# Indexer and score matmuls as 64x64 quarters of the array, value products of two key blocks together

### Which function is being tuned?

```
D_MODEL = 1024; BATCH = 8; SEQ = 2048
N_HEADS = 8; N_KV_HEADS = 2; HEAD_DIM = 64
IDX_HEADS = 8; IDX_DIM = 64; TOPK_MAX = 256; Q_BLOCK = 128
D_FF = 4 * D_MODEL
...
    def one_block(args):
        qb, qib, wib, blk = args
        t = blk * Q_BLOCK + jnp.arange(Q_BLOCK)
        logits = jnp.einsum("bqhd,bsd->bqhs", qib, ki).astype(jnp.float32)
        score = jnp.einsum("bqh,bqhs->bqs", wib.astype(jnp.float32),
                           jax.nn.relu(logits)) * idx_scale
        causal = key_pos[None, :] <= t[:, None]
        score = jnp.where(causal[None], score, -jnp.inf)
        _, sel = lax.top_k(score, k_sel)
        ...
        att = jnp.einsum("bqgrd,bqkgd->bqgrk", qg, kg).astype(jnp.float32) * attn_scale
        att = jnp.where(valid[:, :, None, None, :], att, -jnp.inf)
        p = jax.nn.softmax(att, axis=-1).astype(vg.dtype)
        o = jnp.einsum("bqgrk,bqkgd->bqgrd", p, vg)
...
    mix = jnp.sum(g * proj, axis=2) @ w_o[l]
    h = layer_norm(ALPHA * x + mix, ln1_g[l], ln1_b[l])
    ff = jnp.square(jax.nn.relu(h @ w_up[l])) @ w_down[l]
    x = layer_norm(ALPHA * h + ff, ln2_g[l], ln2_b[l])
```

### What does the change do?

Logits (`ixa`), weighted sums (`ixb`) and scores (`sc`) are issued as 64x64 quarters: each former half-array matmul of logits and scores becomes two, of 64 output rows each. Two query blocks (2p and 2p+1) go through the indexer side by side; block 2p+1 has its two halves of 64 queries swapped, so that the sums of the two blocks use the four quarters between them (two diagonal, two off it), two banks at a time. The diagonal blocks shrink to 64 columns. The relu buffers hold four pairs of heads. Value products come for two key blocks at a time (`GROUP` 2), with six exponential buffers in place of four. The gate values have four buffers in place of two. The scheduler's durations, its banks and its shapes are set anew.

```
-RELUS = 8
+RELUS = 4
-RING = 4
-GROUP = 1
+RING = 6
+GROUP = 2
-IX = [(i, kc, h) for i in range(2, NT) for kc in range(n_kc(i)) for h in range(8)]
+IX = [(p, kc, hh) for p in range(1, PAIRS + 1) for kc in range(n_kc(2 * p)) for hh in range(4)]
...
+def slot(i, kc, hh):
+
+    return (2 * IX_AT[i // 2, kc, hh] + i % 2) % RELUS
+
+
+def ixb_before(i, kc, hh):
+
+    return ("ixb",) + before(IX, IX_AT[i // 2, kc, hh], RELUS // 2)
...
 def index_units(p):
 
-    units = []
-    for i in (2 * p, 2 * p + 1):
-        units.append(("dw", i))
-        for kc in range(n_kc(i)):
-            units += [("ixa", i, kc, hh) for hh in range(4)] + [("rl", i, kc, hh) for hh in range(4)] + [("ixb", i, kc, h) for h in range(8)] + [("ixe", i, kc)]
-        units.append(("range", i))
-    return units
+    tiles = (2 * p, 2 * p + 1)
+    units = [("dw", i) for i in tiles]
+    for kc in range(n_kc(2 * p)):
+        for kind in ("ixa", "rl"):
+            units += [(kind, i, kc, hh) for hh in range(4) for i in tiles]
+        units += [("ixb", p, kc, hh) for hh in range(4)] + [("ixe", i, kc) for i in tiles]
+    return units + [("range", i) for i in tiles]
...
 DMA_RATE = 0.18
 SAME_SHAPE = 20
-BANKS = {"sc": (0, 1, 2, 3), "ixl": (0, 1, 2, 3, 4), "acc": (4, 6, 7), "sacc": (5,)}
+BANKS = {"sc": (0, 1, 2, 3), "ixl": (0, 1, 2, 3), "acc": (4, 5, 6, 7), "sacc": (4, 5, 6, 7)}
...
-    return {"sc": "rows", "ixa": "rows", "pv": "columns"}.get(unit[0], "whole")
+    return {"sc": "quarters", "ixa": "quarters", "ixb": "quarters", "pv": "columns"}.get(unit[0], "whole")
...
-    k.sgs = [at((198 + 4 * i) * KB, "sgs%d" % i, [2, 512], F32) for i in range(2)]
+    k.sgs = [at(o * KB, "sgs%d" % i, [2, 512], F32) for i, o in enumerate((198, 202, 178, 66))]
...
             for e in range(2):
-                nc.tensor.matmul(banks[e].f32[:, 0:n], k.qiT[m % 2][64 * e:64 * e + 64, hh, (i_ % 4) * 128:(i_ % 4 + 1) * 128],
-                                 k.kiT2[64 * e:64 * e + 64, kc * 512:kc * 512 + n], start=True, stop=True).then_inc(*done.on(("ixl", i_, kc, 2 * hh + e)))
+                for c in range(2):
+                    q, to = (i_ % 4) * 128 + 64 * c, 64 * (c ^ i_ % 2)
+                    i = nc.tensor.matmul(banks[e].f32[to:to + 64, 0:n], k.qiT[m % 2][64 * e:64 * e + 64, hh, q:q + 64],
+                                         k.kiT2[64 * e:64 * e + 64, kc * 512:kc * 512 + n], start=True, stop=True)
+                i.then_inc(*done.on(("ixl", i_, kc, 2 * hh + e)))
             done.name(u)
         elif kind == "ixb":
-            _, i_, kc, h = u
-            n = ix_cols(i_, kc)
-            if h == 0:
-                bank(("sacc", i_, kc))
-            a = ("rl", i_, kc, h // 2)
-            pe.wait_ge(*pool.at(("dw", i_)))
-            pe.wait_ge(*by(a).at(a))
-            nc.tensor.matmul(ps.of(("sacc", i_, kc)).f32[:, 0:n], k.dw[i_ % 2][:, h, :], k.rtmp[:, IX_AT[i_, kc, h] % RELUS, 0:n],
-                             start=(h == 0), stop=(h == 7)).then_inc(*done.on(u))
+            _, pair, kc, hh = u
+            for t in range(2):
+                if hh == 0:
+                    bank(("sacc", 2 * pair + t, kc))
+                a = ("rl", 2 * pair + t, kc, hh)
+                pe.wait_ge(*by(a).at(a))
+                pe.wait_ge(*pool.at(("dw", 2 * pair + t)))
+            for e in range(2):
+                for t in range(2):
+                    n = ix_cols(2 * pair + t, kc)
+                    for r in range(2):
+                        to = 64 * (r ^ t)
+                        i = nc.tensor.matmul(ps.of(("sacc", 2 * pair + t, kc)).f32[to:to + 64, 0:n], k.dw[t][64 * r:64 * r + 64, 2 * hh + e, :],
+                                             k.rtmp[64 * r:64 * r + 64, slot(2 * pair + t, kc, hh), e, 0:n], start=(hh == 0 and e == 0), stop=(hh == 3 and e == 1))
+            i.then_inc(*done.on(u))
...
             for g in range(2):
-                nc.tensor.matmul(banks[g].f32[:, 0:n], k.kT[64 * g:64 * g + 64, j * 128:(j + 1) * 128], k.qT[m][64 * g:64 * g + 64, hp, c0:512],
-                                 start=True, stop=True).then_inc(*done.on(u + (g,)))
+                for c in range(2):
+                    i = nc.tensor.matmul(banks[g].f32[64 * c:64 * c + 64, 0:n], k.kT[64 * g:64 * g + 64, j * 128 + 64 * c:j * 128 + 64 * c + 64],
+                                         k.qT[m][64 * g:64 * g + 64, hp, c0:512], start=True, stop=True)
+                i.then_inc(*done.on(u + (g,)))
```

The scheduler's durations change with it, among them these:

```
 def mm(n):
-    return n / 2400 + 0.004
+    return n / 2400 + 0.005
 
 
 def act_us(n):
-    return 0.17 + n / 1200
+    return 0.09 + n / 1200
...
-        part("dve", dve_us(ix_cols(i, kc)) + 0.3, after, frees=[("sacc", i, kc)])
+        part("dve", dve_us(ix_cols(i, kc)) + (0.25 if kc == n_kc(i) - 1 else 0.02), after, frees=[("sacc", i, kc)])
...
-                    bank_free[self.bank[g]] = end + 0.1
-                    soonest = min(soonest, end + 0.1)
+                    bank_free[self.bank[g]] = end + 0.2
+                    soonest = min(soonest, end + 0.2)
...
-                    wait = end + lag + (0.0 if e == "pe" and f[0] == "pe" else 0.2)
+                    wait = end + lag + (0.0 if e == "pe" and f[0] == "pe" else 0.28)
```

More of the change, by code:

```diff
@@ L147, in ixa_all @@
 def ixa_all(m):
-    return [("ixa", i, kc, h // 2) for i, kc, h in IX if i // 4 == m and h % 2 == 0]
+    return [("ixa", 2 * p + t, kc, hh) for p, kc, hh in IX for t in range(2) if p // 2 == m]
 MERGE = [(dc, m) for m in range(4) for dc in range(NCH)]
@@ L383, in parts_of @@
         i = u[1]
-        part("pool", 1.92, [("dve", ("ki", i // 4)), ("pe", ("ixb", i - 2, n_kc(i - 2) - 1, 7) if i >= 4 else ("ixb", -1))])
+        part("pool", 1.0, [("dve", ("ki", i // 4)), ("pe", ("ixb", i // 2 - 1, n_kc(i - 2) - 1, 3) if i >= 4 else ("ixb", -1))])
     elif kind == "ixa":
@@ L387, in parts_of @@
         n, m = ix_cols(i, kc), i // 4
-        part("pe", mm(n) + 0.02, [("any", ("kit", kc)), ("any", ("qi", hh, m)), ("pe", ("ixb",) + before(IX, IX_AT[i, kc, 2 * hh + 1], RELUS))], take=[("ixl", i, kc, 2 * hh), ("ixl", i, kc, 2 * hh + 1)])
+        part("pe", mm(n) + 0.02, [("any", ("kit", kc)), ("any", ("qi", hh, m)), ("pe", ixb_before(i, kc, hh))], take=[("ixl", i, kc, 2 * hh), ("ixl", i, kc, 2 * hh + 1)])
     elif kind == "rl":
         _, i, kc, hh = u
-        after = [("pe", ("ixa", i, kc, hh))] + [("pe", ("ixb",) + before(IX, IX_AT[i, kc, 2 * hh + e], RELUS)) for e in range(2)]
-        part("any", evict_us(2 * ix_cols(i, kc)), after, frees=[("ixl", i, kc, 2 * hh), ("ixl", i, kc, 2 * hh + 1)])
+        part("any", evict_us(2 * ix_cols(i, kc)), [("pe", ("ixa", i, kc, hh)), ("pe", ixb_before(i, kc, hh))], frees=[("ixl", i, kc, 2 * hh), ("ixl", i, kc, 2 * hh + 1)])
     elif kind == "ixb":
[L394 to L398, removed]
+        _, pair, kc, hh = u
+        tiles = (2 * pair, 2 * pair + 1)
+        after = [("any", ("rl", i, kc, hh)) for i in tiles] + [("pool", ("dw", i)) for i in tiles]
+        if hh > 0:
+            after.append(("pe", ("ixb", pair, kc, hh - 1)))
+        part("pe", 2 * mm(ix_cols(2 * pair + 1, kc)) + 0.02, after, take=[("sacc", i, kc) for i in tiles] if hh == 0 else [])
     elif kind == "ixe":
         _, i, kc = u
-        after = [("pe", ("ixb", i, kc, 7))]
+        after = [("pe", ("ixb", i // 2, kc, 3))]
         if i >= 6:
@@ L413, in parts_of @@
             after += [("pe", ("mk", i - 2, j0)) for j0 in range(0, i - 1, 8)]
-        part("dve" if i % 2 else "act", 0.30 + n / (960 if i % 2 else 1200) + 0.1, after)
-        part("pool", 1.1 if it < NIT - 1 else 1.6, [("dve" if i % 2 else "act", u)])
+        part("dve" if i % 2 else "act", 0.15 + n / 960 if i % 2 else 0.30 + n / 1200, after)
+        part("pool", 1.2 if it < NIT - 1 else 1.7, [("dve" if i % 2 else "act", u)])
     elif kind == "mask":
@@ L428, in parts_of @@
         masked = [("any", ("mk", i, j0)) for i in range(max(2, 4 * m), 4 * m + 4) for j0 in range(0, i + 1, 8)]
-        part("dve", 0.2 + n / 960, [("act", u), ("dve", ("const",))] + masked)
+        part("dve", 0.12 + n / 960, [("act", u), ("dve", ("const",))] + masked)
         part("pe", mm(n) + 0.02, after, take=[u + (0,), u + (1,)])
@@ L440, in parts_of @@
         n = 4 * m + hp
-        part("dve", 1.8, [("pe", ("pv", m, hp, 4 * m + 4 - GROUP)), ("dve", ("ym", (n - 1) // 4, (n - 1) % 4))])
+        part("dve", 1.85, [("pe", ("pv", m, hp, 4 * m + 4 - GROUP)), ("dve", ("ym", (n - 1) // 4, (n - 1) % 4))])
     elif kind == "ym":
-        part("dve", 0.75, [("dve", ("dn",) + u[1:])], frees=[("acc",) + u[1:] + (g,) for g in range(2)])
+        part("dve", 0.62, [("dve", ("dn",) + u[1:])], frees=[("acc",) + u[1:] + (g,) for g in range(2)])
     elif kind == "cw":
@@ L450, in parts_of @@
         last, back = ((n - 1) // 4, (n - 1) % 4), ((n - 2) // 4, (n - 2) % 4)
```

(62 more changed lines are left out.)

41 lines of the change are left out of this document (22 added, 19 removed).

### What does the profiler show before the change?

How to read it: one execution, slowest core, us unless ns; L and a number is a source line. 1 busy time by engine, 2 the same in 40 slices (tenths; PEclk the granted TensorE clock), 3 DMA queues, 4 the chain that set the end, 5 groups by cost and what they waited for, 6 DMA issues and landing times.

```text
span 1187.5 us, 18960 instructions; the slowest of 8 cores (1176.5 to 1187.5 us)
## 1 busy us (share of the span) xinstructions
PE 1092.2 (92%) x5845; PEld 469.1 (40%) x5845; DVE 665.8 (56%) x1200; ACT 538.4 (45%) x734; POOL 341.1 (29%) x798
## 2 busy tenths in 40 slices
PE   4998878779999888999998799999999999999996
PEld 2444323224333333333333344444444444444442
DVE  1367657478467589777884879723422432243233
ACT  1468765787687844666540444520231023003200
POOL 6267655464143441000232675400000000000000
PEclk9999789789999979999999899999999999999998
DMA  9635779686375735302448585861342244124011
GB/s 144 100 55 71 90 102 148 141 126 150 100 161 142 149 83 133 100 18 99 150 157 272 194 264 214 289 243 71 107 172 78 89 143 159 71 71 178 1 36 54
DMA packets 33347, 152.07 MB, mean 128 GB/s; under 512 B 4960, under 2 KB 5216, under 8 KB 26976
## 3 DMA queue, kind: packets, MB, share of 16 engines
q1 hardware_dynamic: 26352, 115.57, 28.2%
q0 software_dynamic: 6896, 35.28, 20.7%
HBM read 152.55 MB, written 54.53 MB: 174 GB/s over the span
## 4 chain that ended last, share of the span: by engine, by line
PE 77%; issue 7%; DMA 5%; DVE 4%; POOL 4%; ACT 3%; DVEq 0%; POOLq 0%; ACTq 0%; SPq 0%
PE psum L832 39%; PE psum L989 19%; PE psum L927 6%; PE psum L894 4%; PE psum L912 3%; PE psum L963 3%; PE psum L883 2%; DMA g_scr<-sgs 2%; ACT ptile L1064 1%; DMA xr<-x 1%; DMA w_gs<-w_g 1%; DMA xT<-x_t 1%; POOL tk L1474 1%; POOL tk L1472 1%; DVE sgr L1374 1%
## 5 line engine op out<-in xcount | busy, mean ns | idle before, releaser
L832 PE MATMUL psum<-mT,wup 128*128 128x512 bf16 x1024 | 223.6, 379 | 0.4 <-ACT rt L1118 0.4
L989 PE MATMUL psum<-w_dn,upT 128*128 128x512 bf16 x1024 | 221.7, 379 | 0.0
L1064 ACT ACTIVATE ptile<-psum 128x1024 bf16<-128x1024 f32 (+3 forms) x160 | 135.5, 892 | 57.3 <-PE psum L912 57.2
L989 PEld LDWEIGHTS psum<-w_dn,upT 128*128 128x128 bf16 x1024 | 100.2, 98 | 120.8
L832 PEld LDWEIGHTS psum<-mT,wup 128*128 128x128 bf16 x1024 | 99.7, 98 | 119.0 <-issue 0.5
L1118 ACT ACTIVATE rt<-psum 128x512 bf16<-128x512 f32 x128 | 75.7, 596 | 150.1 <-PE psum L832 146.9
L1429 POOL TENSOR_SCALAR mv<-mv 128x1 f32<-128x1 f32 (+1 forms) x36 | 13.6, 378 | 441.2 <-DVE mv L1145 421.0
L1401 DVE TENSOR_TENSOR upT<-rt 128x512 bf16<-128x512 bf16 x128 | 62.0, 492 | 123.6 <-ACT rt L1118 123.6
L832 PE MATMUL psum<-xT,w_gs 128*128 128x512 bf16 x512 | 125.3, 390 | 4.4 <-DMA w_gs<-w_g 4.2
L1280 DVE TENSOR_SCALAR_CACHE_REDUCE junk<-score,tk 128x512 bf16<-128x512 f32 (+6 forms) x70 | 107.8, 1540 | 30.0 <-POOL tk L1476 19.0
L1302 DVE TENSOR_TENSOR ptile<-ptile,maskT 128x1024 bf16<-128x1024 bf16 (+3 forms) x160 | 98.5, 644 | 29.3 <-ACT ptile L1064 29.3
(11 more groups left out here) (115 smaller groups left out, 1369.9 us busy)
## 6 DMA issues: line engine op xcount, KB each, us to landing
wup<-w_up_b SPq DMA_DIRECT2D x32, 1024.0 KB, 4.9
g_scr<-sgs SPq DMA_DIRECT2D x32, 512.0 KB, 4.0
sgr<-g_scr SPq DMA_DIRECT2D x32, 512.0 KB, 4.7
w_up_b<-w_up POOLq DMA_DIRECT2D x16, 512.0 KB, 8.5
w_dn_b<-w_down POOLq DMA_DIRECT2D x16, 512.0 KB, 7.9
w_dn<-w_dn_b SPq DMA_DIRECT2D x8, 1024.0 KB, 10.8
xr<-x SPq DMA_DIRECT2D x16, 512.0 KB, 5.4
h_scr<-nn SPq DMA_DIRECT2D x16, 512.0 KB, 5.2
```

What stands on the lines that cost most here:

```text
L832: i = nc.tensor.matmul(p, w(c), x[:, c, :], start=(c == 0), stop=(c == n - 1))
L989: i = nc.tensor.matmul(b.f32, k.upT[f][:, t * 128:(t + 1) * 128], k.w_dn[f // 4][:, f % 4, half * 512:(half + 1) * 512], start=(f == 0), s ...
L1064: nc.scalar.activation(out=k.ptile[:, a % RING, :, 0:n], in_=ps.both(u + (0,), n), func=AF.Exp, scale=0.125).then_inc(*done.on(("exp", m, ...
```

### What were the times without the change?

| what | before |
|---|---|
| time, median of 3 runs | 1190.32 us (1188.85 to 1197.36) |
| the profiled execution's own time | 1188.65 us |
| its span on the slowest core | 1187.5 us |
| TensorE matmuls, busy | 1092.2 us, 92% |
| VectorE, ScalarE, GpSimd, busy | 665.8, 538.4, 341.1 us |
| instructions of TensorE: matmuls | 5845 |
| share of TensorE in the chain that ended last | 77% |
| ScalarE waiting for the gate store (`g_scr<-sgs`) | 15.7 us in 3 waits, the longest 12.1 us |

### What was expected?

TensorE was taken to bound the kernel where the change acts, from 260 to 560 us. Terms 38 + 10 + 5 - 4 = 49 us, a third not collected, left about 33 us: 1157 us, range 1135 to 1184.

### Did it help?

Change in run time: -3.1%.

The changed kernel takes 1154.14 us, the one before 1190.77 us in the same runs: ratio 0.9689, 95% interval 0.9666 to 0.9713, 36.6 us faster. The kernel before, run again beside the experiments, took 1189.5, 1188.1 and 1189.1 us, and the ratios carry about 0.25% each, so a difference between an experiment and the changed kernel is good to about 3 us.

What follows compares the result with a forecast made beforehand.

Steps and rivals of the forecast that it cites:

- the weighted sums: Indexer sums on TensorE: four 64x64 quarters do two query blocks in one whole-array matmul's time, saving about 38 of 76 us.
- the strongest way to a slower kernel: Indexer quarters run as two pairs: sums save nothing, logits and scores double, about 1233 us; slower by over 1%: 0.11.
- The gate buffers: Gate evictions: four buffers instead of two remove ScalarE's 15.7 us of waits for the gate store, perhaps 5 us gained.
- The switches of shape: TensorE in the indexer: one shape and paired value products save some hundred shape switches, about 10 us.
- The loss by narrow forms: Logits and scores: quarters double instructions but stream no fewer columns; narrow forms lose about 4 us.
- a third is not collected: Of 49 us, about 33 remain: part lies where bisection and evictions idle TensorE, clock drops, fewer banks serve filling projections.

### Why was the prediction right, and which steps of it missed?

The prediction was 1157 us for a measured 1154.1. Its direction and its first cause held. That the number came so close is in part luck, since some terms missed in opposite directions.

**The main cause is the one forecast: the weighted sums.** As four 64x64 quarters for two query blocks at once they need half the streams of the array, 112 of 512 columns, 16 of 384, 12 of 256 and 12 of 128 in place of twice as many, 29 us less of TensorE. With the sums alone put back on the whole array, in the same order and banks, the kernel took 1175.9 us, 22 us more than the changed one, of a total gain of 36.6 us; some 6 of the 22 us are changes of array shape that whole sums beside quartered logits bring (415 against 359 until 640 us). The indexer's last logits start at 368.8 us in the changed kernel, at 387.2 with whole sums, at 402.9 before. Four quarters do run at once: eight of 512 columns hold the engine 0.45 us. So the strongest way to a slower kernel, quarters running two by two, didn't come. The 22 us are what the sums are worth with the rest of the change in place; quartered sums alone on the kernel before weren't tried.

**The size of that term was off.** I forecast 38 us as half of 76 us of busy time. Visits to the sums were short, and busy time counts in each the latency of its last matmul, which overlaps with the next group; the streams alone were 58 us, half of them 29. Counts times the distance between starts would have given it.

**The gate buffers were the largest miss.** I forecast that four buffers remove ScalarE's waits for the gate store, 15.7 us, and bring about 5 us. The waits stayed, 14.4 us in one piece, since one store took 36.9 us to land; yet the buffers are worth far more. With two of them in the changed kernel it took 1173.1 us in the same order and 1176.4 us with an order made for two, 19 and 22 us more. In the kernel before, four of them alone brought 8 us (1180.8). So in the changed kernel they weigh as much as the sums. With two buffers and an order made for them TensorE was busy 115.3 of 143 us from 260 to 403 us at a granted clock of 0.89, with four 126.5 us at 0.95; it waited 23.1 us for ScalarE's exponentials and 16.7 us for its relu in place of 13.3 and 5.3, and the gate projections, which should fill such waits, dragged on until 463.5 us in place of 382.4. Which part of the change makes two buffers too few isn't shown. It may be the sums, whose time TensorE now has to fill with gates, or the value products of two key blocks together, which on the kernel before with its two gate buffers cost 12 us; four gate buffers with only one of these two weren't tried. Step and fault: I priced a buffer by the wait that it had caused before, not by what the changed kernel would ask of it.

**The switches of shape were over-counted and the ring was left out.** I forecast some hundred fewer switches and 10 us. The count until 640 us fell from 422 to 359, 63 fewer, about 6 us at 0.1 us each, and nearly all of them come with the sums, as the count with whole sums shows. Value products one block at a time with four exponential buffers cost about 13 us (1166.6 us), with six buffers 6 to 8 us. So about half of that part is the longer ring, which the forecast didn't name, and the other half is hardly switches either: with one block at a time and six buffers there were 371, only 12 more, while logits waited 19.4 us for ScalarE's relu in place of 5.3. The order is a new one there, and why it waits more stays open. On the kernel before, grouping and ring alone made it 12 us slower (1201 to 1203 us); with its two gate buffers value products stood 19.9 us behind ScalarE's gate evictions. The Trainium skill's page TensorEngine Tiling (Array Packing), section Key Properties, says that changing the mode drains the engine; the 0.54 us that two score streams of 0.217 us held the engine in the kernel before agrees with it.

**The loss by narrow forms didn't show.** I forecast 4 us for logits and scores. With the scores back as row halves the kernel took 1155.3 us, no faster than the changed one; for the logits it wasn't tried alone.

**That a third is not collected was right only as a number.** The terms summed to 49 us, of which 33 were forecast and 36.6 measured. But undoing single parts of the change cost 22 us (sums), 13 us (grouping and ring) and 19 to 22 us (gate buffers), 54 us and more: the parts are not additive. The reason that I gave, that work saved from 100 to 260 us is lost because TensorE stands idle there anyway, failed too. The idle time did stay (busy 125.7 of 160 us, before 126.9), and the stall behind the late gate store lies there; but in the same busy time the changed kernel did more. ScalarE emptied 25 banks of gate projections until 260 us, before 19, and TensorE issued 128 matmuls of value products, before 96: about 14 us of TensorE's work ahead (an estimate, 48 gate matmuls at 0.217 us and 32 of the others at half of that). So some 14 of the 36.6 us stood by then.

**The scheduler's new durations** alone, on the kernel before, gave 1192.9 us: no part of the gain.

### What carries over to other kernels?

Diagonal or block-diagonal products on the whole array waste half of it; two such blocks on complementary quarters share one stream, and four quarters started in 0.22 us here. When the bounding engine is relieved, look at once at the buffers of the work that is to fill it: two more gate buffers were worth 8 us in the kernel before and about 20 us in the changed one. Don't take equal busy time for equal work: from 100 to 260 us TensorE was as busy as before and got ahead all the same. Measure parts by undoing them in the final kernel as well as adding them to the first, since here the two answers for grouping and ring were 13 us gained and 12 us lost.

### What did the runs show of the hardware?

One store of 512 KB took 36.9 us to land where the shortest of its kind took 2.6 us, while weights were being converted and copied through the other queue. The stretches of the kernel after around it (first column us, last three the granted clock, the DMA share, GB/s):

```profile
185.00:205.00 20.00, 17.92 (x160) 7.73 (x161) 16.58 (x28) 19.15 (x27) 12.22 (x42) 1.00 1.01 148
205.00:222.00 17.00, 5.89 (x49) 2.33 (x48) 9.63 (x26) 2.69 (x4) 5.31 (x15) 0.74 0.78 121
```

The store is issued at 185.07 us and lands at 222 us. The DMA engines' mean share is 1.01 from 185 to 205 us and 0.78 until 222, so the store had other traffic beside it nearly all the while; what exactly it stood behind these rows don't show. The Trainium skill's page DMA: Bandwidth & Descriptors, section Queues, rings and completion order, has every DMA engine take turns between the queues that have work; the late store fits that, but no run here took the copies away.

After the stall, in which TensorE did next to nothing from 211 to 223 us, it came back at half pace. The stretches of the kernel after, finer:

```profile
211.00:218.00 7.00, 0.00 (x0) 0.00 (x0) 3.82 (x14) 0.00 (x0) 0.91 (x2) 0.65 0.77 97
218.00:223.00 5.00, 0.08 (x2) 0.11 (x4) 0.00 (x0) 0.84 (x2) 0.00 (x0) 0.50 0.74 188
223.00:226.00 3.00, 3.00 (x16) 1.37 (x16) 0.00 (x0) 3.00 (x5) 1.15 (x6) 0.50 1.02 224
...
230.00:234.00 4.00, 3.95 (x25) 1.59 (x25) 3.03 (x3) 3.69 (x6) 2.96 (x11) 1.00 1.30 136
```

The granted clock is 0.50, the 1.2 GHz level, until 226 us, and 1.00 again from 230; pairs of value products start 0.43 us apart at 223 us and 0.22 us apart at 233 us. The eight pairs from 222.9 us on took 3.4 us where they take 1.7 at the full clock, so this stall of 12 us cost about 2 us more in its wake (an estimate).
